# Gates as columns, four places for modulation blocks, filling products, and one group's rows turned by DMA

### Which function is being tuned?

```python
def _layer(x, mod, p, ctx_ckv=None, ctx_kr=None, rope=None):
    shift_a, scale_a, gate_a, shift_f, scale_f, gate_f = mod      # silu(cond) @ w_mod + b_mod, in six parts of 1024
    h = _rms(x, p['g_attn_pre']) * (1.0 + scale_a) + shift_a
    proj = h @ p['w_in']                                          # cq 256 | ckv 128 | kr 32 | u 512 | v 512
    u, v = gelu(proj[..., i2:i3]), gelu(proj[..., i3:])
    q = (_rms(cq, p['g_q']) @ p['w_uq'])                          # 8 heads, 64 + 32
    k, val = _expand_kv(ckv, kr, p['w_ukv'])                      # latent tokens also read 256 cached ones
    attn = _attend(q, k, val)
    sgu = _sgu(u, v, ...)                                         # layernorm, 128x128 position mixer per group
    mix = jnp.concatenate([attn, sgu], axis=-1) @ p['w_o']
    x = x + gate_a * _rms(mix, p['g_attn_post'])
    h = _rms(x, p['g_ffn_pre']) * (1.0 + scale_f) + shift_f
    f = jnp.square(jax.nn.relu(h @ p['w_ff1'])) @ p['w_ff2']
    return x + gate_f * _rms(f, p['g_ffn_post'])
```

### What was edited?

It has six parts. (1) The gate blocks 4, 5, 10 and 11 are computed as columns, like shift and scale, with their weights' columns permuted on the host so that four neighbouring values share a partition; bias and gain come from the transposed small rows, and the small loads of bias and gain rows are gone. (2) Blocks 4 to 11 have four places instead of two, in the order WMB_OF. (3) The output weights wait for the last users of places 0 and 1 only; the residual load r.P0.0 stands ahead of w2.0. (4) PE gets 65 products into banks that are not read: 24 and 21 between the first modulation blocks, 6 ahead of the first latents and 14 behind them. (5) The normed rows of P1 are turned by four DMA transposes issued by SyncE, and VectorE scales and shifts all eight blocks in place; TensorE's transposes of them and ScalarE's share are gone. (6) Units of WORK move by a few places to suit.

```diff
-    "m.2 bs m.1 m.3 lat.0 lat.1 c uqr ctx x.O m.4 u v ones m.5 x.P0 m.6 m.7 m.8 m.9 m.10 m.11 o x.P1 r.S w2.0 r.P0.0 r.P0.1 w1.1 w1.0 w2.1 w1.3 w1.2 w2.3 w2.2 w1.5",
+    "m.2 bs m.1 m.3 lat.0 lat.1 c uqr ctx x.O m.4 u v ones m.5 x.P0 m.6 m.7 m.8 m.9 m.10 m.11 o x.P1 r.S r.P0.0 w2.0 r.P0.1 w1.1 w1.0 w2.1 w1.3 w1.2 w2.3",
...
-    wmB = [put("F", 8 * i, "wmB%d" % i, [128, 8, 512], BF16) for i in range(2)]
+    wmB = [put(*at, "wmB%d" % i, [128, 8, 512], BF16) for i, at in enumerate((("F", 0), ("F", 8), ("V", 0), ("GF", 0)))]
+    WMB_OF = (2, 0, 1, 3, 0, 1, 3, 2)
...
         def modulation(j, i):
...
-            if (j // 2) % 3 == 2:
+            for a in range(4) if (j // 2) % 3 == 2 else range(2 * i, 2 * i + 2):
                 for kc in range(8):
-                    mm = pe.matmul(b.ap[0:2, 0:512], sT[:, 2 * kc:2 * kc + 2], w[:, kc, :], start=kc == 0, stop=kc == 7)
+                    mm = pe.matmul(b.ap[:, 2 * a:2 * a + 2], w[:, kc, a * 128:(a + 1) * 128], sT[:, 2 * kc:2 * kc + 2], start=kc == 0, stop=kc == 7)
...
+        def warm(b, key, n):
+            claim(b, key)
+            for k in range(n):
+                pe.matmul(b.ap[:, 0:512], ident_bf[:, :], XNB["S"][:, k % 4, 0:512], start=True, stop=True)
...
         first_modulation(0)
         first_h()
-        for j in (2, 1, 3):
-            first_modulation(j)
+        first_modulation(2)
+        warm(Q[7], "warm2", 24)
+        first_modulation(1)
+        warm(Q[7], "warm1", 21)
+        first_modulation(3)
...
+        warm(Q[4], "warmh", 6)
         first_latents()
+        warm(S[0], "warml", 14)
...
+        def scaled_h(g, kc):
+            if kc == 0:
+                dve.wait_ge(*hT_in.at((g, 3)))
+            dve.tensor_scalar(out=HT[g][:, kc, :], in0=HT[g][:, kc, :], scalar1=modA[:, 0, kc, 0:1], scalar2=modB[:, 0, kc, 0:1], op0=ALU.mult, op1=ALU.add)...
...
-                if n >= 2:
-                    i = 0 if (MODS[n - 2] // 2) % 3 == 2 else 1
-                    pool.wait_ge(*m_bank(MODS[n - 2], i).full.at(("m", MODS[n - 2], i)))
+                before = [k for k in range(n) if WMB_OF[k] == WMB_OF[n]]
+                if before:
+                    p = MODS[before[-1]]
+                    i = 0 if (p // 2) % 3 == 2 else 1
+                    pool.wait_ge(*m_bank(p, i).full.at(("m", p, i)))
+                elif WMB_OF[n] == 3:
+                    pool.wait_ge(*lat_bank("O", 3).full.at(("lat", "O", 3)))
...
         def output_weights():
-            for j in MODS[-2:]:
+            for j in [[k for k in MODS if wm(k)[0] is wmB[i]][-1] for i in range(2)]:
...
-            sp.dma_start(out=gate_mem[j // 6, j % 2], in_=bm[j % 2][0:2, :])...
+            sp.dma_start(out=gate_mem[j // 6, j % 2].rearrange("c (p a) -> p c a", a=4), in_=gate_cols[:, 2 * (j // 6) + j % 2, :, :])...
...
+        def turned_h(g):
+            p = full_before(g)
+            for i in range(4):
+                if i == 0:
+                    sp.wait_ge(*bank("u.%s.3" % p).full.at(("u", p, 3)))
+                    sp.wait_ge(*bank("v.%s.3" % p).full.at(("v", p, 3)))
+                    sp.wait_ge(*lat_bank(p, 3).full.at(("lat", p, 3)))
+                sp.wait_ge(*xnb_dve.at((g, i)))
+                sp.dma_start_transpose(out=HT[g][:, :, i * 128:(i + 1) * 128], in_=XNB[g][:, i, :]).then_inc(hT_in.mark((g, i), 16), 16)
```

More of the change, by code:

```diff
@@ L67 @@
     "v.S.2 s.S.4.0 pv.S.3.2 s.S.4.1 K.S.3.512 park.3 vs.S.0 u.S.0 v.S.3 u.S.1 s.S.4.2 u.S.2 u.S.3 pv.S.4.0 vs.S.1 vs.S.2 lT.O vs.S.3 s.S.5.0 pv.S.4.1",
[18 rows of a table removed]
[18 rows of a table added]
 ]
 LOADS = [
-    "m.2 bs m.1 m.3 lat.0 lat.1 c uqr ctx x.O m.4 u v ones m.5 x.P0 m.6 m.7 m.8 m.9 m.10 m.11 o x.P1 r.S w2.0 r.P0.0 r.P0.1 w1.1 w1.0 w2.1 w1.3 w1.2 w2.3 w2.2 w1.5",
-    "w2.4 w1.4 w2.5 w1.6 w1.7 w2.6 w2.7",
+    "m.2 bs m.1 m.3 lat.0 lat.1 c uqr ctx x.O m.4 u v ones m.5 x.P0 m.6 m.7 m.8 m.9 m.10 m.11 o x.P1 r.S r.P0.0 w2.0 r.P0.1 w1.1 w1.0 w2.1 w1.3 w1.2 w2.3",
+    "w2.2 w1.5 w2.4 w1.4 w2.5 w1.6 w1.7 w2.6 w2.7",
 ]
@@ L112, in build_program @@
     meta = din("meta", [2])
-    grow = din("grow", [98, 128])
+    grow = din("grow", [122, 128])
     w_mod = din("w_mod", [12, 128, 8, 512])
-    b_mod = din("b_mod", [12, 512])
-    g_post = din("g_post", [2, 2, 512])
     w_lat = din("w_lat", [128, 8, 448])
@@ L171, in build_program @@
     quarter = small("quarter", [128, 1], F32)
-    cols = small("cols", [128, 98], F32)
+    cols = small("cols", [128, 122], F32)
     sT = small("sT", [128, 16], BF16)
@@ L179, in build_program @@
     bnl = small("bnl", [128, 4, 2, 6], F32)
-    agg = small("agg", [128, 4, 2, 2], F32)
+    gate_cols = put("S", 14.75, "gate_cols", [128, 4, 2, 4], F32)
+    agg = put("O", 14.875, "agg", [128, 4, 2, 2], F32)
     bnv = small("bnv", [128, 4, 6], F32)
     assert const_at[0] <= REGION["GF"], const_at[0] - REGION["CONST"]
-    rows = put("GF", 0, "rows", [98, 128], F32)
+    rows = put("GF", 0, "rows", [122, 128], F32)
     g_row = put("R", 0, "g_row", [1, 1152], F32)
@@ L228, in build_program @@
     G_f = put("GF", 0, "G_f", [128, 2, D], F32)
-    bm = [put("V", 2 * i, "bm%d" % i, [128, 512], F32) for i in range(2)]
-    gp = [put("V", 4 + 2 * i, "gp%d" % i, [128, 512], F32) for i in range(2)]
-    wmB = [put("F", 8 * i, "wmB%d" % i, [128, 8, 512], BF16) for i in range(2)]
+    wmB = [put(*at, "wmB%d" % i, [128, 8, 512], BF16) for i, at in enumerate((("F", 0), ("F", 8), ("V", 0), ("GF", 0)))]
+    WMB_OF = (2, 0, 1, 3, 0, 1, 3, 2)
     XF = {g: [put("F" if g == "S" else "J", 4 * t, "xf%s%d" % (g, t), [128, D], F32) for t in range(4)] for g in ("O", "S", "P0", "P1")}
@@ L286, in build_program @@
     mt_in = sig("mt_in")
-    wm_in = [sig("wm%d_in" % i) for i in range(6)]
-    bm_in = [sig("bm%d_in" % i) for i in range(2)]
-    gp_in = [sig("gp%d_in" % i) for i in range(2)]
+    wm_in = [sig("wm%d_in" % i) for i in range(8)]
     g_row_in = sig("g_row_in")
@@ L327, in build_program @@
     hid_dve = sig("hid_dve")
+    hT_in = sig("hT_in")
+    h_dve = sig("h_dve")
     turned_in = sig("turned_in")
@@ L442, in wm @@
     def wm(j):
-        return (wmA[j], wm_in[j]) if j < 4 else (wmB[MODS.index(j) % 2], wm_in[4 + MODS.index(j) % 2])
+        i = 0 if j < 4 else WMB_OF[MODS.index(j)]
+        return (wmA[j], wm_in[j]) if j < 4 else (wmB[i], wm_in[4 + i])
     def kT(g, h, c0, m):
@@ L470, in pe_program @@
         pe.wait_ge(*const.at("ident_f"))
-        pe.matmul(Q[4].ap[:, 0:98], rows[0:98, :], ident_f[0:98, 0:98], start=True, stop=True).then_inc(Q[4].full.mark("cols"))
+        pe.matmul(Q[4].ap[:, 0:122], rows[0:122, :], ident_f[0:122, 0:122], start=True, stop=True).then_inc(Q[4].full.mark("cols"))
         claim(Q[5], "sT")
@@ L565, in normal_h @@
                     assert ("u", "S", 3) in issued and ("lat", "S", 3) in issued
-                if g == "P1":
-                    assert ("u", "P0", 3) in issued and ("lat", "P0", 3) in issued
             claim(b, ("h", g, kc))
@@ L573, in latent @@
         def latent(g, t):
-            if t == 0:
+            if t == 0 and g == "P1":
+                pe.wait_ge(*h_dve.at((g, 7)))
+            if t == 0 and g != "P1":
                 for kc in range(8):
@@ L668, in gate_v @@
             if g != "S":
-                pe.wait_ge(*h_bank(g, 7).out_dve.at(("h", g, 7)))
+                pe.wait_ge(*(h_dve.at((g, 7)) if g == "P1" else h_bank(g, 7).out_dve.at(("h", g, 7))))
             for kc in range(8):
@@ L935, in turn_queries @@
                 act.wait_ge(*b.full.at(("cT", g, 1)))
-                act.activation(out=cqnT[:, 1, :], in_=b.ap.bitcast(BF16)[:, 0:512], func=AF.Copy, scale=cols[:, 33:34]).then_inc(b.out_act.mark(("cT", g, 1)))
+                act.activation(out=cqnT[:, 1, :], in_=b.ap.bitcast(BF16)[:, 0:512], func=AF.Copy, scale=cols[:, 25:26]).then_inc(b.out_act.mark(("cT", g, 1)))
         def query(g, h):
@@ L1098, in dve_program @@
         dve.wait_ge(*Q[4].full.at("cols"))
-        dve.tensor_copy(cols[:, :], Q[4].ap[:, 0:98]).then_inc(Q[4].out_dve.mark("cols"))
+        dve.tensor_copy(cols[:, :], Q[4].ap[:, 0:122]).then_inc(Q[4].out_dve.mark("cols"))
         dve.wait_ge(*Q[4].out_dve.at("cols"))
-        dve.scalar_tensor_tensor(out=cols[:, 50:66], in0=cols[:, 50:66], scalar=1.0, in1=cols[:, 0:16], op0=ALU.add, op1=ALU.mult)
-        dve.scalar_tensor_tensor(out=cols[:, 82:98], in0=cols[:, 82:98], scalar=1.0, in1=cols[:, 16:32], op0=ALU.add, op1=ALU.mult).then_inc(prep_dve.mark("gain"))
+        dve.scalar_tensor_tensor(out=cols[:, 42:58], in0=cols[:, 42:58], scalar=1.0, in1=cols[:, 0:16], op0=ALU.add, op1=ALU.mult)
+        gain2 = cols[:, 74:90].rearrange("p (k c) -> p k c", c=2)
+        dve.scalar_tensor_tensor(out=gain2, in0=gain2, scalar=1.0, in1=cols[:, 16:24].unsqueeze(2).to_broadcast([128, 8, 2]), op0=ALU.add, op1=ALU.mult).then_inc(prep_dve.mark("gain"))
         dve.wait_ge(*silu_act.at("c"))
@@ L1157, in first_modulation @@
             dve.wait_ge(*b.full.at(("m", j, 0)))
```

(58 more changed lines are left out.)

### Where does the old version spend its time?

How to read it: one execution, slowest core, us unless ns; L and a number is a source line. 1 busy time by engine, 2 the same in 40 slices (tenths; PEclk the granted TensorE clock), 3 DMA queues, 4 the chain that set the end, 5 groups by cost and what they waited for, 6 DMA issues and landing times.

```text
span 650.4 us, 13104 instructions; the slowest of 8 cores (640.6 to 650.4 us)
## 1 busy us (share of the span) xinstructions
PE 575.1 (88%) x4175; PEld 352.1 (54%) x4175; DVE 322.5 (50%) x731; ACT 288.4 (44%) x620; POOL 38.3 (6%) x83
## 2 busy tenths in 40 slices
PE   2355798888796998979999999999999999999996
PEld 1332454555243543445566666676666666666762
DVE  4617756567366798664532533253353335325332
ACT  3436979764457447653442332252233234224231
POOL 8100100000101001020100000000000000000000
PEclk9857998797797999978999999999999999999999
DMA  8999962678694043979999020013012001101001
GB/s 184 168 165 233 172 170 57 98 110 146 119 198 164 1 87 130 159 122 163 172 171 182 27 78 1 0 66 34 2 55 44 1 1 70 30 1 66 2 1 66
DMA packets 23058, 60.42 MB, mean 93 GB/s; under 512 B 11589, under 2 KB 12857, under 8 KB 18898
## 3 DMA queue, kind: packets, MB, share of 16 engines
q0 software_dynamic: 9072, 48.32, 39.7%
q1 hardware_dynamic: 13922, 11.26, 6.5%
HBM read 86.25 MB, written 6.96 MB: 143 GB/s over the span
## 4 chain that ended last, share of the span: by engine, by line
PE 70%; DMA 10%; issue 6%; DVE 6%; ACT 5%; POOL 2%; DVEq 0%; ACTq 0%; POOLq 0%
PE ps L804 25%; PE ps L818 21%; DMA w_lat_bf<-w_lat 5%; PE ps L775 5%; PE ps L831 4%; DMA xfP<-xp 4%; PE ps L722 2%; PE ps L582 2%; DMA wmB<-w_mod 2%; PE ps L671 1%; PE ps L679 1%; ACT PT L983 1%; PE ps L538 1%; PE ps L746 1%; PE ps L508 1%
## 5 line engine op out<-in xcount | busy, mean ns | idle before, releaser
L804 PE MATMUL ps<-h2T,w 128*128 128x256 bf16 x1536 | 197.6, 275 | 3.6 <-DVE h2T L1493 2.2
L804 PEld LDWEIGHTS ps<-h2T,w 128*128 128x128 bf16 x1536 | 150.0, 98 | 59.6 <-issue 6.3
L818 PE MATMUL ps<-w,hid 128*128 128x512 bf16 x640 | 160.4, 380 | 0.0
L1048 ACT ACTIVATE rl<-ps 128x256 f32<-128x256 f32 x192 | 73.3, 383 | 194.0 <-PE ps L804 189.0
L1513 DVE TENSOR_TENSOR hid<-rl 128x256 bf16<-128x256 f32 x166 | 69.8, 424 | 140.5 <-ACT rl L1048 139.5
L818 PEld LDWEIGHTS ps<-w,hid 128*128 128x128 bf16 x640 | 62.2, 98 | 47.8 <-issue 0.6
L983 ACT ACTIVATE PT<-ps 128x1024 bf16<-128x1024 f32 x56 | 56.1, 1020 | 18.6 <-PE ps L722 9.8
L775 PE MATMUL ps<-w_o_bf,catT 128*128 128x512 bf16 x192 | 49.1, 403 | 0.9 <-issue 0.5
L1056 ACT ACTIVATE junk<-ps 128x512 bf16<-128x512 f32 x24 | 14.4, 601 | 37.3 <-PE ps L818 23.9
L775 PEld LDWEIGHTS ps<-w_o_bf,catT 128*128 128x128 bf16 x192 | 19.1, 102 | 21.9 <-issue 6.1
L1468 DVE TENSOR_TENSOR otmp<-ps,G_a 128x512 f32<-128x512 f32 x24 | 16.6, 690 | 27.7 <-ACT junk L992 27.6
(11 more groups left out here) (285 smaller groups left out, 686.5 us busy)
## 6 DMA issues: line engine op xcount, KB each, us to landing
w<-w_ff POOLq DMA_DIRECT2D x16, 1024.0 KB, 20.1
wmB<-w_mod POOLq DMA_DIRECT2D x8, 1024.0 KB, 10.7
wmA<-w_mod POOLq DMA_DIRECT2D x4, 1024.0 KB, 19.6
xfP<-xp POOLq DMA_DIRECT2D x8, 512.0 KB, 19.0
xfS<-xs POOLq DMA_DIRECT2D x4, 512.0 KB, 7.4
xfO<-xs POOLq DMA_DIRECT2D x4, 512.0 KB, 40.7
w_o_bf<-w_o POOLq DMA_DIRECT2D x1, 2048.0 KB, 17.1
x<-xs POOLq DMA_DIRECT2D x4, 512.0 KB, 7.3
```

Of the source, the lines that this page charges most:

```text
L804: mm = pe.matmul(b.ap[:, 0:256], w1[fc // 4][:, kc, (fc % 4) * 128:(fc % 4 + 1) * 128], h2T[sg % 2][:, kc, :], start=kc == 0, stop=kc == 7)
L818: mm = pe.matmul(b.ap, hid[r][:, i * 128:(i + 1) * 128], w2[fc // 4][:, fc % 4, half * 512:(half + 1) * 512], start=fc == 0, stop=fc == 31)
L1048: act.activation(out=rl[fc % 2][:, :], in_=b.ap[:, 0:256], func=AF.Relu).then_inc(b.out_act.mark(("f1", sg, fc)))
```

### How long did it take before?

| what | value |
|---|---|
| time, median of 3 runs | 653.05 us (651.84 to 653.16) |
| the profiled execution: its own time | 651.41 us |
| its span, slowest core (2) | 650.4 us |
| spans of the eight cores | 640.6 to 650.4 us |
| mean granted TensorE clock, by core | 0.942 to 0.971 |
| PE busy | 575.1 us, 88% |
| PE weight load, DVE, ACT busy | 352.1, 322.5, 288.4 us |
| chain that ended last | PE 70%, DMA 10%, issue 6%, DVE 6%, ACT 5% |
| DMA | 60.42 MB written, mean 93 GB/s |

### Faster or slower?

Run time went down by 1.1%.

The changed kernel takes 644.63 us (median of 4 runs) against 653.11 us for the kernel before, measured beside it: the ratio is 0.989, 95% interval 0.984 to 0.994, and by the medians the time is 8.5 us shorter. One of the four runs before took 664.6 us in the chip's slower state and is left out of the ratio. The profiled execution took 644.59 us; its cores span 636.2 to 643.5 us, against 640.6 to 650.4 us before. Core 6 is the slowest and is shown here; core 2 was shown of before.

What follows compares the result with a forecast made beforehand. In the first 300 us PE carries most of the chain of waits, transfers take over around the last context group; 7 + 2 + 1.5 = 10.5 us, some lost in static order, so 9 us: 644 us, range 637 to 650.

Steps and rivals of the forecast that it cites:

- The places, forecast 7 us: First 300 us: with four places blocks, output weights and last group's rows load earlier; 7 of 9.9 us idle PE back.
- about even: Gates as columns, on PE: 32 narrow products took 0.99 us where the eight wide ones cost about 1.8.
- The rows turned by DMA, forecast 2 us gained: Last group's rows: 32 transposes leave PE, 2.4 us, less what new waits cost: 2 us.
- The filling products, forecast 1.5 us: Front: latent products run at a higher clock, about 2 us less; the wait behind them passes on perhaps 1.5.
- 1.5 for losses: From 10.5 us at full pass-through to 9 us: some is lost in the static order of VectorE and ScalarE.
- The way to a slower kernel: Second feed-forward weights wait behind a residual load; gate writes and DMA transposes hold up the last group: 656 us; slower 0.05.

### Why the forecast time was met, and which steps of it were not

The kernel became 8.5 us faster, 644.63 us, and the main cause is the four places for modulation blocks. With everything changed but the places, the kernel took 653.8 us, no different from the one before. Two kernels that differ by the places alone, both with the rows turned on TensorE and without filling products, took 653.45 us with two places and 643.2 us with four; by their ratios to the kernel before, 0.999 and 0.987, the places are worth 8.0 us. The forecast was 644 us, but it is a sum of three terms of which one was read in the wrong place and one had the wrong sign. That it met the time so closely is in good part luck: the misses cancel.

**The places, forecast 7 us: the size held, half of the reason did not.** The forecast took 4.3 us of idle PE time between 160 and 180 us and 5.5 us between 180 and 200 us for waits on transfers: the last modulation block, and behind it the rows of the last group. The first is right, and larger than its idle time. Before, PE waited 1.6 to 3.8 us for block 11, and on the core with the longest wait the eight wide products then took 3.57 us, at a lower clock (0.83 in that stretch), where block 10's took 1.89; after, both blocks took 0.94 us with no wait. That is 5.3 us between the latents of the first context group (P0) and its products with w_u, in the mean of the eight cores; an estimate of 1.9 of them is the narrower products of the gate blocks (two blocks, 0.94 us for 1.89), which came with the same change. The second is wrong. The rows' load was issued 15.5 us earlier, as forecast, and bought nothing by itself: from the first w_u products to the last squares of the rows it was 14.5 us before and 14.4 after, and PE's wait behind it was 4.6 us on seven of the eight cores before (5.2 on the eighth, the one that the forecast read) and 4.6 to 4.7 us on all eight after. ScalarE had waited for the rows on that one core alone, 0.47 us. What holds PE there, as the timelines read, is the order of the two engines that make the keys of the next scores: VectorE is busy for 6.1 us without a pause (four normed blocks, a query cast, an output product's scaling, then the copy and the cast of the keys) and ends the wait, and ScalarE, with four squares of 1.05 us ahead of its copy of a key block, is done only 0.5 us sooner. No run changed that order. The step that failed is the one that took an idle stretch under a transfer in the chain of waits for that transfer's doing; the row of ScalarE on that core,

```profile
193.45 1.06 ACT L871 ACTIVATE xnbP<-xfP 128x1024 bf16<-128x1024 f32 x1 [0.47 <-DMA xfP<-xp]
```

had the answer before the change was made. Early rows matter in that the gain made ahead of them can pass: with two places and the rest of the change ScalarE waited for them on all eight cores, 2.48 and 2.35 us on one of them, and the last squares came 2.9 us later, in the mean, than before the change.

**The gates as columns, "about even", were even only in front of a wait.** 32 narrow products take 0.94 us where the eight wide ones took 1.89 at full clock, so "even" did not follow from the two numbers that the forecast itself gave, 0.99 and about 1.8 us. With two places, the rows turned on TensorE and no filling products, the time saved on products went into the wait for block 11 and into slower products behind it: on one core the wait rose from 1.88 to 4.30 us and the next 16 products took 4.22 us for 3.62, and the kernel stayed at 653.45 us. What they bring with four places was not measured apart; the 1.9 us above is an estimate.

**The rows turned by DMA, forecast 2 us gained: 3.1 us lost.** The forecast counted the transposes taken off TensorE (2.4 us) and gave 0.4 us for new waits. With them back on TensorE the kernel took 641.5 us instead of 644.6, and its last group's latent products came 2.3 us earlier in the mean of the cores. The loss has two parts. The residual rows of the latent group, 2 MB, are issued by GpSimd 2.8 to 4.6 us ahead of the transposes, and one of the four transposes' issues then takes 3.4 to 5.2 us instead of 1.3. And VectorE's order is fixed: while it waits for the turned rows (4.1 us in the mean of the cores) it doesn't free the bank of an output product, and PE stands 2.1 to 4.6 us. With the residual load alone issued some 13 us earlier the kernel took 641.3 us, the longest issue fell to 1.3 to 2.4 us and that wait to 1.8 us. That these two transfers run on the same hardware is what the Trainium skill says ("DMA: Bandwidth & Descriptors", section "Issuing engines are not separate DMA queues"): loads issued by GpSimd and by SyncE interleave on the same 16 DMA engines. The trace agrees, 5.09 us for one issue with the load in flight.

**The filling products, forecast 1.5 us: 2 to 4 us.** The mechanism held. The latent products took 6.2 us instead of 8.2 on the cores shown, in a stretch whose clock rose from 0.72 to 1.00, and the query transposes behind them start 2.0 us earlier in the mean, where the forecast let 1.5 pass. With the rows turned on TensorE, leaving them out cost 0.6% by the ratios of two sets of runs (4.0 us), and 2.1 us in the mean of the cores; the two sizes are not reconciled. Left out of the whole change they cost 8.1 us by the medians and 5.1 in the mean of the cores, and VectorE's wait for the turned rows then went up to 10.3 us on the slowest core. What goes beyond the 2 to 4 us is put down to the collision of load and transposes by that wait alone, and why leaving them out made it worse is open.

The sum came out because 7 + 2 + 1.5 less 1.5 for losses stands for about 8 us from the places, 2 to 4 from the filling products and 3 lost at the DMA transposes: a miss of 5 us in one term is made up by the others and by the deduction. The way to a slower kernel that was named in the forecast was half true: the transposes did hold up the last group, but the second feed-forward weights behind the residual load cost nothing that shows: with that order kept and two places, TensorE transposes and no filling products the kernel took 653.45 us beside 653.82.

### What carries over to other kernels?

Before an idle stretch is put down to a late transfer, look at the engine that consumes it: if that engine hardly idles in front of it (here 0.47 us, on one core of eight), the order of the engines is the limit, and an earlier transfer buys nothing there by itself. And look at more than one core: the same wait of 4.60 us on seven cores is the mark of a fixed order, which the one core read did not show. When a load is held back by the release of its place, more places can pay twice, in the wait and in the slower products that followed it here. Work taken off a busy engine and given to the DMA engines needs two looks: at what else is in flight at that moment, and at what stands behind the wait in the order of the engine that takes the result.

### What did the runs show of the hardware?

- DMA transposes of 128 x 1024 bf16 were issued in 1.3 us each and landed 3.1 us later at the shortest; with a 2 MB load of another queue issued 0.4 to 4.6 us before the first of them, the longest issue of the four took 3.4 to 6.9 us, and the four in a row up to 14.84 us.
- Eight products with 512 columns took 1.89 us, and 3.57 us behind 3.80 us of idle PE. (Idle time alone does not settle it: on another core they took 1.89 us behind 2.66 us of idle PE, on a third 3.29 us behind 1.55.) The longer time is close to the lower of TensorE's two levels (1.2 and 2.4 GHz). That an idle array is held at the lower level and released by activity is what the Trainium skill says ("TensorE: Matmul & The Clock Gate", section "What's actually happening"); the front agrees: 65 products that nobody reads raised the granted clock from 0.72 to 1.00 in the stretch from 40 to 50 us on the cores shown, and on all eight the latent products that came next ran faster.
- The cores of one execution differed by 4.3 to 10.1 us, and the time is the slowest core's, so a cost that differs from core to core counts by more than its mean: without the filling products PE's wait for an output product's bank, behind the turned rows, was 2.0 to 9.4 us on the eight cores, 4.8 in the mean and 9.4 on the slowest.
